# Five light products ahead of the first projection, and two one-row products beside each product of its first half piece

## The diff under test

`light_products()` is called once, between the first layer of the sine network and the first projection. It multiplies the small table by part of itself five times, 33 rows deep, into PSUM bank 7, whose content nobody reads. In the first half piece, each of the eight products now has two products ahead of it, of one row of ones with one row of ones (128 columns), into the same bank. TensorE therefore waits also for the constants that GpSimd sets. The parameter `k_from`, which was always 0, is gone.

```diff
+LIGHT_PRODUCTS = 5
...
+            def light_products():
+
+                for _ in range(LIGHT_PRODUCTS):
+                    pe.matmul(ps[:, 7, 0:S], mlp_sb[:, 0:P], mlp_sb[:, 0:S], start=True, stop=True)
+
+            def quiet_product():
+
+                pe.matmul(ps[:, 7, 0:P], ones[0:1, :], ones[0:1, :], start=True, stop=True)
+                pe.matmul(ps[:, 7, P:2 * P], ones[0:1, :], ones[0:1, :], start=True, stop=True)
...
-                def multiply_piece(w, k_first, k_last, k_from=0):
+                def multiply_piece(w, k_first, k_last, quiet=False):
                     for t in range(4):
                         for k in range(k_first, k_last):
-                            c = (k - k_from) * HALF + t * P
+                            if quiet:
+                                quiet_product()
+                            c = k * HALF + t * P
...
                     pe.wait_ge(first_landed, 16)
                     pe.wait_ge(gained, 2)
-                    multiply_piece(first_sb[:, GAIN_COLS + 2 * S:], 0, 2)
+                    pe.wait_ge(constants_set, 3)
+                    multiply_piece(first_sb[:, GAIN_COLS + 2 * S:], 0, 2, quiet=True)
...
             mlp_layer(0)
+            light_products()
             project(0, 0)
```

## The program it belongs to

```python
def reference(x, mem, g_mix, w_in, ...):
    p = rms_norm(x, g_mix[l]) @ w_in[l]          # (256, 2048) @ (2048, 5120)
    p_conf, p_hyena = p[..., : 2 * CONF_WIDTH], p[..., 2 * CONF_WIDTH:]
    y_conf = conformer_conv_group(p_conf, ...)   # GLU, 31 taps, LayerNorm, swish
    k2 = hyena_filters(length, w1, b1, w_inner, b_inner, w_filt, sin_freq)
    y_hyena = hyena_group(p_hyena, ..., k2, skip)
    x = x + jnp.concatenate([y_conf, y_hyena], axis=-1) @ w_out[l]
    x = x + cross_attention(rms_norm(x, g_xattn[l]), rms_norm(mem, g_mem[l]), w_q[l], w_k[l], w_v[l], w_o[l])
    x = x + conv_glu_ffn(rms_norm(x, g_ffn[l]), w_ffn_up[l], ...)
# hyena_filters begins with the sine network on 33 features of each position:
    h = jnp.sin(freq * (z @ w1 + b1))
    for i in range(2):
        h = jnp.sin(freq * (h @ w_inner[i] + b_inner[i]))
```

## The kernel as it stood

| what | before |
|---|---|
| three runs, median | 867.34 us (846.0 to 869.92) |
| profiled execution | 846.03 us |
| span of its slowest core (core 2) | 844.2 us |
| PE, matmul, busy | 674.5 us (80%) |
| PEld, weight load, busy | 290.6 us (34%) |
| DVE, ACT, POOL busy | 209.9, 96.2, 60.5 us |
| moved by DMA | 276.94 MB, mean 328 GB/s |
| chain that ended last | DMA 52%, PE 37%, DVE 6% |
| granted TensorE clock of the eight cores | 0.984 to 0.993 |

### Profiler output for the unedited kernel

The page is one execution under the profiler, slowest core; times in us unless marked ns, Lnnn a source line. Parts: engine busy times, 40 slices in busy tenths (PEclk is TensorE's granted clock), DMA queues, the critical chain, the costliest instruction groups (busy, mean ns, idle before and its releaser), DMA issues.

```text
span 844.2 us, 6901 instructions; the slowest of 8 cores (840.4 to 844.2 us)
## 1 busy us (share of the span) xinstructions
PE 674.5 (80%) x2944; PEld 290.6 (34%) x2944; DVE 209.9 (25%) x285; ACT 96.2 (11%) x152; POOL 60.5 (7%) x58
## 2 busy tenths in 40 slices
PE   7999999999979999799986666666666665766665
PEld 5767335666623334463321111111111111111111
DVE  3466855976561022210010000000000000000001
ACT  2112211150102311010010100000000000000011
POOL 0632040220200000020000000000000000000000
PEclk9999999999998999999999999999999999999999
DMA  9999999999999999989999999999999999999993
GB/s 296 347 285 288 321 339 338 349 295 323 334 338 347 345 315 345 347 305 321 342 345 347 331 340 344 345 335 336 347 344 334 337 342 344 342 335 342 342 342 127
DMA packets 39579, 276.94 MB, mean 328 GB/s; under 512 B 4803, under 2 KB 4836, under 8 KB 7164
## 3 DMA queue, kind: packets, MB, share of 16 engines
q1 hardware_dynamic: 37552, 268.87, 93.9%
q0 software_dynamic: 1712, 7.42, 3.3%
q10 hardware_dynamic: 284, 0.21, 0.1%
HBM read 276.22 MB, written 0.26 MB: 327 GB/s over the span
## 4 chain that ended last, share of the span: by engine, by line
DMA 52%; PE 37%; DVE 6%; POOL 2%; issue 2%; ACT 1%; SPq 0%; DVEq 0%; POOLq 0%
DMA slot<-weights 48%; PE ps L489 12%; PE ps L542 7%; PE ps L500 5%; PE ps L620 3%; DMA decay_sb<-decay 3%; PE ps L587 2%; PE ps L854 2%; PE ps L894 2%; DVE tap_product L1358 1%; PE ps L655 1%; POOL squares L409 1%; DMA first_sb<-first_in 1%; PE ps L672 1%; DVE conf L1361 1%
## 5 line engine op out<-in xcount | busy, mean ns | idle before, releaser
L500 PE MATMUL ps<-slot,xf_t 128*64 128x512 f32 x704 | 173.2, 615 | 93.7 <-DMA slot<-weights 93.6
L489 PE MATMUL ps<-slot,h_ff 128*64 128x512 f32 x352 | 86.7, 614 | 48.2 <-DMA slot<-weights 45.7
L500 PEld LDWEIGHTS ps<-slot,xf_t 128*64 128x64 f32 x704 | 44.7, 138 | 214.9 <-DMA slot<-weights 140.5
L542 PE MATMUL ps<-x_tok,slot 128*128 128x256 f32 x496 | 110.3, 381 | 0.0
L542 PEld LDWEIGHTS ps<-x_tok,slot 128*128 128x128 f32 x496 | 93.7, 190 | 19.7 <-issue 7.8
L489 PEld LDWEIGHTS ps<-slot,h_ff 128*64 128x64 f32 x352 | 22.9, 138 | 111.4 <-DMA slot<-weights 61.1
L1563 DVE TENSOR_TENSOR ffn_product<-ps,par 128x384 f32<-128x384 f32 x11 | 6.1, 558 | 187.9 <-PE ps L942 187.9
L1162 ACT ACTIVATE gate_val<-ps,rstd_masked 128x512 f32<-128x512 f32 x11 | 7.6, 687 | 361.6 <-PE ps L500 361.6
L1574 DVE TENSOR_TENSOR h_ff<-ps,gate_silu 128x128 f32<-128x128 f32 x11 | 3.2, 293 | 178.8 <-ACT gate_silu L1168 178.8
L489 PE MATMUL ps<-slot,y_t 128*64 128x512 f32 x128 | 30.4, 619 | 0.4 <-DVE y_t L1351 0.4
L489 PE MATMUL ps<-slot,xg_t 128*64 128x512 f32 x128 | 29.2, 599 | 0.0
(11 more groups left out here) (204 smaller groups left out, 558.1 us busy)
## 6 DMA issues: line engine op xcount, KB each, us to landing
slot<-weights SPq DMA_DIRECT2D x251, 1024.0 KB, 32.6
mem_sb<-mem_n POOLq DMA_DIRECT2D x1, 2048.0 KB, 14.0
x_tok<-x_rest_t SPq DMA_DIRECT2D x1, 1536.0 KB, 14.9
w_filt_sb<-w_filt POOLq DMA_DIRECT2D x6, 256.0 KB, 15.5
decay_sb<-decay POOLq DMA_DIRECT2D x2, 768.0 KB, 18.1
skip_sb<-skip POOLq DMA_DIRECT2D x4, 256.0 KB, 10.2
first_sb<-first_in SPq DMA_DIRECT2D x1, 776.0 KB, 5.5
decay_sb<-decay SPq DMA_DIRECT2D x1, 768.0 KB, 21.8
```

What stands on the lines that cost most here:

```text
L489: mm = pe.matmul(ps[rows(g), banks + b, :], stationary, w[:, c:c + HALF], start=start, stop=stop)
L500: mm = pe.matmul(ps[rows(g), bank, :], stationaries(k, g), w[:, c:c + HALF], start=start and k == 0, stop=stop and k == 1)
L542: mm = pe.matmul(ps[:, bank + t // 2, (t % 2) * S:(t % 2 + 1) * S], w[:, c:c + P], xg_all[:, 4 * q + k, :], start=(q == 0 and k == 0 and t ...
```

## Forecast, written ahead of the run

TensorE was taken to set the pace, DMA share near 1 beside it. The half piece would end 4.8 us late, idle time might absorb one of these, so about 4 us on 867.34 gave 871 us, range 847 to 877.

## Measured

Run time went up by 4.4%.

The changed kernel is slower. Its median is 885.06 us (882.72 to 888.68, 8 runs) against 866.78 us (843.76 to 870.32, 10 runs) for the kernel before; the ratio of the comparable runs is 1.0442, 95% interval 1.0382 to 1.0501. That ratio holds more than the change's own delay: in every execution of the changed kernel at least two cores had a mean granted clock of 0.96 or less (0.81 from 40 to 200 us on cores 0 to 3 of the profiled one), while in the profiled execution of the kernel before all eight had 0.98 to 0.99. So I read the cost of the change itself from core 4, whose mean clock was near 0.99 in both profiled executions: its span went from 840.7 to 854.8 us, by 14.1 us. The medians differ by 18.3 us, 2.1%.

What follows compares the result with a forecast made beforehand.

Steps and rivals of the forecast that it cites:

- a clock raised by light work: Ahead of the first half piece, light products could raise TensorE's clock and give back 2.2 us of its slow start.
- loads of 0.19 us as the rhythm: In the first half piece, weight loads set the pace: 48 loads make 9.1 us instead of 5.80, ending 4.8 us late.
- The rival on the slow side: TensorE's clock stays low through light, quiet and next pieces: 12 us late, then 18 us, thus 886 us; chance 0.03.
- The delay of the light products: Ahead of the half piece, ten light instructions last about 4.1 us, ending 1.5 us after it could start.
- a delay counts nearly in full: A TensorE delay kept until 370 to 380 us reaches the end nearly in full; about 4 us expected there.
- the slack: Room in the weight slots, spent from 370 to 380 us, where the DMA share falls to 0.79 while TensorE is busy.

## Afterwards

### Why the prediction was wrong

**What made it slower.** The one-row products beside each real product (the company) hold TensorE at its lower level, 1.2 GHz instead of 2.4, for the whole first half piece, which takes 18.3 us instead of 5.8, and the weight transfers pass that delay on to the end. Of the 12.5 us in between, 8.2 are the lower clock; the other 4.3 are the work of the company and the pauses where one row and 128 rows alternate. With the company alone the kernel took 885.37 us where the kernel before took 871.14; with the light products alone it took 871.74; with both, but the company 128 rows deep, it took 874.33.

**The time and the chances.** The forecast was 871 us, a range of 847 to 877, and 0.95 for a change within 2%. The median was 885.06 us and the ratio 1.044. The chance of slower, 0.03, was far too small, since the case that brought it had been named.

**The step that failed: a clock raised by light work, and loads of 0.19 us as the rhythm.** The sum took 48 weight loads at 0.19 us, 9.1 us, and so TensorE 4.8 us late after the half piece; on core 4 it was 13.7 us late (27.39 against 13.74). A load of 0.19 us belongs to the higher clock. The loads in the half piece took 287 to 333 ns, and it lasted 18.3 us. The forecast had seen that light products need not raise the clock, but judged that case unlikely. With nothing but the light products ahead, the half piece took 5.89 us in the mean of the eight cores, the same as before, so they don't raise it. And when the same one-row company stood beside the second half, after the clock had risen, a group (one real product and its two of company) took 1.27 us until the granted clock fell to 0.50, and 2.30 us from then on. Of 18.4 us for eight such groups, the lower clock alone is 8.2 us (8 times 1.03).

**The rhythm, and the term that was missing: changes of depth.** The loads were taken as the rhythm, and a multiplication of 128 columns at half of 0.226 us was set aside. With company 128 rows deep, at the higher clock, two such multiplications with their two loads took 0.22 us, 0.11 each: the columns set the pace and the loads overlap, so 48 loads are no measure of it. What the forecast put at nothing was the change of depth. With one depth throughout, a group took 1.71 us at the lower clock; with one row beside 128 rows it took 2.30. The 12.5 us by which the half piece is longer come out of measured parts: 16 products of company at 0.43 us make 6.9, the changes of depth 8 times 0.59, thus 4.7, and the eight real products, all at 0.85 us instead of 5.8 us together, 1.0; the sum is 12.6. Even at the higher clock eight groups of 1.27 us would take 10.2 us. That the forecast had 9.1 for that case is chance: its loads stood in for the changes of depth that it lacked.

**The rival on the slow side.** It said: the clock stays low through light, quiet and the next pieces, 12 us late after the half piece, 18 us late after one piece more, 886 us. The first half of it held for the clock, and nearly for the size: it put the half piece at 16.2 us by its loads, and 18.3 were measured. The second did not: the first piece of full-depth work brought the clock back, and its second half took 4.81 us on core 4 against 3.54, so 1.3 us and not 6. Its 18 us on top of 867.34 make 885.3 us, not 886. That this lies near the median is luck: the 14.1 us of core 4 on the same 867.34 come to 881 us.

**The delay of the light products.** 1.5 us was put down for them. When they stood alone the median rose by 0.6 us, 871.74 against 871.14, and the medians of single cores by 0.3 to 3.6 us. This small term isn't settled more closely.

**That a delay counts nearly in full.** This step held. On core 4 the second layer of the sine network started 14.9 us later, and the span grew by 14.1 us. The share of the DMA engines in use there fell to 0.79 to 0.95 in stretches where it had been about 1, 13.6 us missing in all. One point was too narrow: the slack was taken to run out at 370 to 380 us, and with a delay of this size the share already fell at 80 to 120 and 180 to 240 us.

**What stays open.** The change's own delay doesn't make the whole ratio of 1.044. On cores 0 to 3 of the profiled execution the granted clock was 0.81 from 40 to 200 us, and they took 878.0 to 882.7 us where cores 4 to 7 took 851.6 to 857.4, some 24 us more. Every execution of the changed kernel had at least two cores with a mean clock of 0.96 or less, and none took under 882.72 us; four of the ten times of the kernel before are 843.76 to 848.45 us. Whether the change brings this about was not tested; core 4, free of it, lost 14.1 us all the same, which is 1.7%, and on a chip where each core's mean clock was the same with and without the company, within 0.003, the company alone cost 14.2 us. Nor was it separated whether the few rows or the pauses between the products let the clock fall in the mixture; one-row products in a block, without such pauses, didn't raise it.

### What to carry to other kernels

Here filler work of 1 or 33 rows was no warm-up for TensorE: it did not raise the clock ahead of the real work, and one-row products mixed with the real ones lowered a clock already won, although the engine was busy in every window. Depths between 33 and 128 rows were not measured. Whoever wants to bridge a slow start should price the filler at the lower clock and with its changes of depth, and weigh that against the 2.2 us that the slow start cost on core 2 (5.80 against 3.62). And where DMA and TensorE are both near full in the early stages, a delay of TensorE isn't hidden by the full queue; it comes out at the end almost whole.

### What the runs showed of the hardware

The share of busy time did not tell the clock. PE was busy without a gap from 16 to 30 us when the one-row company stood beside the second half, and the granted clock still went from 1.00 to 0.50. The page "TensorE: Matmul & The Clock Gate" of the Trainium skill, section "What's actually happening", says that the throttled state is the default and that activity releases it. By that rule alone one would expect the long block of one-row products to end at the higher clock. The runs agree with it for work of full depth: beside company 128 rows deep the clock had risen by the third group on core 0. They do not agree for the block: 12.7 us of work 1 and 33 rows deep without a break ended at the lower clock, and the measurement decides.

The column of the granted clock is blind to the first stretch: it reads 1.00 from the start of the changed kernel, while the weight loads take 287 to 333 ns instead of 190. At the start of a kernel the clock is read from the loads' durations.

A product one row deep beside one 128 rows deep costs a pause: 0.59 us in a group of three products at the lower clock (2.30 against 1.71), and 0.39 us at the higher (1.27 against 0.88). Where all three were 128 rows deep there was none. With one depth, the load of a company product started while the product ahead was still running (12.54 us, 0.21 us ahead of its own multiplication); in the changed kernel the first load after each change of depth started together with its own multiplication (11.42 and 12.57 us on core 4). The page "TensorE: Matmul & The Clock Gate" of the Trainium skill, section "The mechanism", says that weight loads are pulled ahead of running products when their groups of rows don't conflict or when they go to the background weight buffer. The trace agrees for the loads of one depth; what holds them back in the mixed case no run here isolated.
